# Moving the decay factors, the first norm and the mixer transposes to other places in the instruction order

**Trace summary.** The page is one execution under the profiler, slowest core; times in us unless marked ns, Lnnn a source line. Parts: engine busy times, 40 slices in busy tenths (PEclk is TensorE's granted clock), DMA queues, the critical chain, the costliest instruction groups (busy, mean ns, idle before and its releaser), DMA issues.

```text
span 10280.8 us, 133203 instructions; the slowest of 8 cores (10199.5 to 10280.8 us)
## 1 busy us (share of the span) xinstructions
PE 5845.7 (57%) x43468; PEld 4447.5 (43%) x43468; DVE 3469.9 (34%) x6807; ACT 2847.3 (28%) x5886; POOL 1887.6 (18%) x2409
## 2 busy tenths in 40 slices
PE   6055565565656555666665655656555555556434
PEld 6034444444444444444444444444444444444323
DVE  0033433333333343333333343333333334333022
ACT  0022222323323223223223223233223322323112
POOL 0111122212121112211111112211212111222111
PEclk9966667777666667676666667677776767777666
DMA  6912222222322222222322222222322222223323
GB/s 159 163 53 72 77 87 91 95 87 99 94 76 83 72 77 87 92 95 91 108 71 78 70 76 89 91 99 87 108 85 78 80 71 78 89 93 89 96 81 97
DMA packets 371651, 915.42 MB, mean 89 GB/s; under 512 B 103072, under 2 KB 158752, under 8 KB 370848
## 3 DMA queue, kind: packets, MB, share of 16 engines
q1 hardware_dynamic: 309472, 879.20, 26.6%
q0 software_dynamic: 61504, 27.71, 2.5%
HBM read 868.57 MB, written 65.91 MB: 91 GB/s over the span
## 4 chain that ended last, share of the span: by engine, by line
PE 38%; DVE 20%; ACT 14%; issue 12%; DMA 10%; POOL 6%; DVEq 1%; ACTq 0%; POOLq 0%; SPq 0%
PE pb L230 38%; DVE cacc L230 6%; DMA wring<-wd_s 3%; POOL small L230 2%; DVE Yb L230 2%; POOL t L230 2%; ACT em L230 2%; ACT Pb L230 2%; DVE small L230 2%; DVE scb L230 2%; ACT xn_bf L230 1%; DMA wring<-wu_s 1%; DMA cctx<-sconv 1%; DVE R L230 1%; DVE kn L230 1%
## 5 line engine op out<-in xcount | busy, mean ns | idle before, releaser
L230 PE MATMUL pb<-ffTt,wring 128*128 128x256 bf16 (+1 forms) x8704 | 1080.9, 289 | 402.8 <-POOL ffTt L230 339.8
L230 PE MATMUL pb<-h2T,wring 128*128 128x256 bf16 (+1 forms) x8704 | 1066.3, 284 | 238.7 <-DMA wring<-wu_s 119.9
L230 PEld LDWEIGHTS pb<-ffTt,wring 128*128 128x128 bf16 x8704 | 878.3, 105 | 585.1 <-issue 438.0
L230 PEld LDWEIGHTS pb<-h2T,wring 128*128 128x128 bf16 x8704 | 856.8, 103 | 444.5 <-issue 319.5
L230 POOL TENSOR_TENSOR ffTt<-fft 128x256 bf16<-128x256 f32 (+1 forms) x1088 | 674.3, 620 | 1552.3 <-ACT fft L230 1472.2
L230 DVE SCALAR_TENSOR_TENSOR cacc<-R,cw,cacc 128x256 f32<-128x256 f32 (+1 forms) x1224 | 730.1, 597 | 133.1 <-DVE cacc L230 6.0
L230 DVE TENSOR_TENSOR xg<-pb,xg 128x512 f32<-128x512 f32 x264 | 170.5, 687 | 1756.4 <-PE pb L230 1756.4
L230 POOL TENSOR_TENSOR small<-small,misc 128x16 f32<-128x16 f32 (+1 forms) x132 | 259.6, 1966 | 2300.3 <-DVE small L230 2300.3
L230 ACT ACTIVATE yT<-pb,modT 128x256 f32<-128x256 f32 (+1 forms) x544 | 224.8, 464 | 1593.1 <-PE pb L230 1593.1
L230 PE MATMUL pb<-win_sb,hT 128*128 128x512 bf16 (+1 forms) x2640 | 568.6, 374 | 28.2 <-DVE S L230 11.9
L230 PE MATMUL pb<-identb,xn_bf 128*128 128x128 bf16 x1056 | 133.6, 306 | 718.1 <-ACT xn_bf L230 714.0
(11 more groups left out here) (159 smaller groups left out, 9296.1 us busy)
## 6 DMA issues: line engine op xcount, KB each, us to landing
wring<-wu_s SPq DMA_DIRECT2D x544, 512.0 KB, 4.3
wring<-wd_s SPq DMA_DIRECT2D x544, 512.0 KB, 4.3
wring<-wa_s SPq DMA_DIRECT2D x204, 512.0 KB, 3.4
wring<-wo_s SPq DMA_DIRECT2D x136, 512.0 KB, 6.0
xg<-xp SPq DMA_DIRECT2D x64, 512.0 KB, 4.3
y_p<-xg SPq DMA_DIRECT2D x64, 512.0 KB, 3.2
xg<-w_mod SPq DMA_DIRECT2D x24, 1024.0 KB, 5.9
wring<-w_up POOLq DMA_DIRECT2D x16, 512.0 KB, 9.5
```

The source lines that it names most:

```text
L230: return P.add(eng, lambda e: getattr(e, meth)(*a, **kw), reads=reads, writes=writes)
```

**Starting point.**

- time, median of 2 runs: 10230.26 us (10230.11 to 10230.41)
- the profiled execution, its own time / span of its slowest core: 10282.33 / 10280.8 us
- busy: PE, PEld, DVE, ACT, POOL: 57%, 43%, 34%, 28%, 18%
- chain that ended last, by engine: PE 38%, DVE 20%, ACT 14%, issue 12%, DMA 10%, POOL 6%
- one group, 4950 to 5250 us: PE busy, mean granted clock: 175.5 us, 0.64
- tail and next front, 4950 to 5085: PE busy 85.1 of 135, clock 0.69
- down projection, 5085 to 5127: PE busy 38.5 of 42, clock 0.78
- first body, 5127 to 5179: PE busy 19.7 of 52, clock 0.54
- projection of tile 1, 5179 to 5190: PE busy 10.6 of 11, clock 0.74
- second body, 5190 to 5250: PE busy 21.6 of 60, clock 0.51
- start of the next tail, 5250 to 5310: PE busy 34.5 of 60, clock 0.63
- POOL scales the four decay blocks of tile 1 (t<-cst,sc): from 5196.14 to 5199.70 us

**Task.**

```python
sh1, sc1, g1, sh2, sc2, g2 = modulation(c, w_mod, b_mod)
h = rmsnorm(x, norm1_g) * (1 + sc1) + sh1
proj = h @ w_in
# group A: causal conv (width 4) + SiLU, l2norm of q and k, gated delta rule in chunks
g = -exp(a_log) * softplus(proj[..., AA:QB] + dt_bias)      # log decay
gc = cumsum(g); decay = exp(gc[:, None] - gc[None, :])      # lower triangle
# group B: RMS-normed q and k, softmax over a band of the 8 chunks before, relative bias
x = x + g1 * (concatenate([o_a, o_b]) @ w_out)
h = rmsnorm(x, norm2_g) * (1 + sc2) + sh2
x = x + g2 * (square(relu(h @ w_up)) @ w_down)
```

**Patch.**

- The decay factors of a tile (`gU`, four matmuls, `Exp`, two masks) leave `gdn_tile` and become `gdn_decay`: for tile 0 it is called in the front, behind the gate columns; for tile 1 ahead of `tile_front(1)`. The small scales `sc2` get two dependency handles, `SCA` and `SCB`, in place of one. (`SCB` is also the name of the attention score buffers' list, defined further down, and that later definition is the one in force.)
- Norms write their discarded squares into `xn_bf` and no longer into `em`.
- Norm 1 of both tiles of the next group moves from its front to between `tile_front(1)` and the second body; `load_x` of that group moves to the start of this one.
- `tile_back(0)` moves into the second body, ahead of its fourth round.
- Three steps of the next front run before the tail starts, then two for each step of the tail.
- Of the two squares in each block of the up projection, the first goes to DVE, the second stays on POOL.

```diff
-            E("act", "activation", [XG[sl][ti]], SQL + [SMN], out=sq[:], in_=xt, func=AF.Square, accum_out=smn[:, 0:1])
+            E("act", "activation", [XG[sl][ti]], [XN, SMN], out=xn_bf[:], in_=xt, func=AF.Square, accum_out=smn[:, 0:1])
...
+        def gdn_decay(ti):
+            SC = SCA[ti]
...
+            for h in range(4):
+                E("pool", "tensor_scalar", [SC, CST], [GU], out=gU[:, h * 128:(h + 1) * 128], in0=UPi, scalar1=sc2[:, ti, 12 + h:13 + h], scalar2=None, op0=ALU.mult)
+            for h in range(4):
+                E("pe", "matmul", [GU, CST], PBK[GC], pbk[GC][:, h * 128:(h + 1) * 128], lhsT=gU[:, h * 128:(h + 1) * 128], rhs=LOWs, start=True, stop=True)
+            E("act", "activation", PBK[GC], [ESB], out=Esb, in_=pbk[GC][:], func=AF.Exp)
...
             E("act", "activation", PBK[bank], SCg, out=sc2[:, 0:ntl, 16:28], in_=pbk[bank][:, 0:ntl * 12].rearrange("p (t c) -> p t c", t=ntl), func=AF.Exp)
+            gdn_decay(0)
             yield
...
             while alive:
+                rnd += 1
+                if hook is not None and rnd == hook[0]:
+                    hook[1]()
+                    hook = None
...
-                    E("pool", "tensor_tensor", [FFT[fs]], [FFB], out=ffT(f, 0, N), in0=fft[fs][:, 0:N], in1=fft[fs][:, 0:N], op=ALU.mult)
+                    E("dve" if s2 == 0 else "pool", "tensor_tensor", [FFT[fs]], [FFB], out=ffT(f, 0, N), in0=fft[fs][:, 0:N], in1=fft[fs][:, 0:N], op=ALU.mult)
...
-            for ti in range(ntl):
-                tseq = t0 + ti
-                if ti > 0:
-                    tile_front(b, ti, tseq, bprojs[ti], is_sample, sidx, nkf)
-                    tile_back(ti - 1)
-                tile_body(b, ti, tseq, 4 if is_sample else tseq, slot_of, is_sample, sidx, nkf)
             if can_pipe(g):
                 Gn = groups[g + 1]
                 load_x(g + 1, Gn["b"], Gn["t0"], Gn["ntl"], False, 0)
+            for ti in range(ntl):
+                tseq = t0 + ti
+                hook = None
+                if ti > 0:
+                    gdn_decay(ti)
+                    tile_front(b, ti, tseq, bprojs[ti], is_sample, sidx, nkf)
+                    hook = (4, lambda ti=ti: tile_back(ti - 1))
+                    if ti == ntl - 1 and can_pipe(g):
+                        Gn = groups[g + 1]
+                        for tj in range(Gn["ntl"]):
+                            norm_to_hT((g + 1) % 2, tj, 0, Gn["b"])
+                        early_norm[g + 1] = True
+                tile_body(b, ti, tseq, 4 if is_sample else tseq, slot_of, is_sample, sidx, nkf, hook)
...
                 fg = front_gen(g + 1)
                 ta = fa = True
+                for _ in range(3):
+                    fa = fa and step(fg)
                 while ta or fa:
                     if ta:
                         ta = step(tg)
-                    if fa:
-                        fa = step(fg)
+                    for _ in range(2):
+                        fa = fa and step(fg)
```

More of the change, by code:

```diff
@@ L269, in build_nc @@
         gsil2 = [sb("gsil%d" % i, [128, 512], F32) for i in range(2)]; GSIL2 = [Buf("gsil%d" % i) for i in range(2)]
-        sc2 = sb("sc2", [128, 2, 48], F32); SC2 = [Buf("sc2_0"), Buf("sc2_1")]
+        sc2 = sb("sc2", [128, 2, 48], F32); SCA = [Buf("sca_0"), Buf("sca_1")]; SCB = [Buf("scb_0"), Buf("scb_1")]
         small = sb("small", [128, 128], F32); SMG = Buf("smallg"); SMA = Buf("smalla")
@@ L466, in build_nc, with bc4 @@
         pool_banks.remove(PV)
+        def gdn_decay(ti):
+            SC = SCA[ti]
+            def bc4(c):
+                return ap3(sc2, 128, [[1, 4], [0, 128]], off=ti * 48 + c)
+            for h in range(4):
[3 more added lines that the diff above has]
+            E("act", "activation", PBK[GC], [ESB], out=Esb, in_=pbk[GC][:], func=AF.Exp)
+            E("dve", "tensor_tensor", [ESB, CST], [ESB], out=Esb.rearrange("p (h e) -> p h e", h=4), in0=Esb.rearrange("p (h e) -> p h e", h=4),
+              in1=ap3(cst, 128, [[0, 4], [1, 128]], off=3 * 128), op=ALU.mult)
+            E("pool", "tensor_tensor", [SC, CST], [MBB], out=MBt.rearrange("p (h e) -> p h e", h=4), in0=ap3(cst, 128, [[0, 4], [1, 128]], off=2 * 128),
+              in1=bc4(36), op=ALU.mult)
         def gdn_tile(b, ti, is_sample):
@@ L477, in gdn_tile @@
             MIXA = MIXA2[ti]
-            SC = SC2[ti]
+            SC = SCA[ti]
+            SCK = SCB[ti]
             def bc4(c):
@@ L484, in bcs @@
                 return ap3(small, 128, [[1, 4], [0, 128]], off=c)
[L485 to L493, removed]
             for h in range(4):
@@ L500, in gdn_tile @@
             for i, c in enumerate((4, 28, 32)):
-                E("dve", "tensor_tensor", PBK[TR] + [SC], [KN3], out=kn3[:, i, :].rearrange("p (h e) -> p h e", h=4), in0=kt3, in1=bc4(c), op=ALU.mult)
+                E("dve", "tensor_tensor", PBK[TR] + [SCK], [KN3], out=kn3[:, i, :].rearrange("p (h e) -> p h e", h=4), in0=kt3, in1=bc4(c), op=ALU.mult)
             E("dve", "tensor_tensor", PBK[TR] + [SC], [VBT], out=vbt[:].rearrange("p (h e) -> p h e", h=4), in0=vt3, in1=bc4(8), op=ALU.mult)
@@ L593, in gdn_tile @@
             E("dve", "tensor_reduce", [T1], [SMG], out=small[:, 44:48], in_=t1[:].rearrange("p (h e) -> p h e", h=4), axis=AX.X, op=ALU.add)
-            E("dve", "tensor_tensor", [SC], [SMG], out=small[:, 60:64], in0=rq, in1=rq, op=ALU.mult)
+            E("dve", "tensor_tensor", [SCK], [SMG], out=small[:, 60:64], in0=rq, in1=rq, op=ALU.mult)
             E("dve", "tensor_tensor", [SMG], [SMG], out=small[:, 60:64], in0=small[:, 60:64], in1=small[:, 44:48], op=ALU.mult)
@@ L597, in gdn_tile @@
             E("pool", "tensor_tensor", [SMG, MISC], [SMG], out=small[:, 60:64], in0=small[:, 60:64], in1=ap3(misc, 128, [[0, 4]]), op=ALU.pow)
-            E("dve", "tensor_tensor", [SMG, SC], [SMG], out=small[:, 48:52], in0=small[:, 60:64], in1=rq, op=ALU.mult)
+            E("dve", "tensor_tensor", [SMG, SCK], [SMG], out=small[:, 48:52], in0=small[:, 60:64], in1=rq, op=ALU.mult)
             E("dve", "tensor_tensor", [OT, SMG], [OT], out=ot[:].rearrange("p (h e) -> p h e", h=4), in0=ot[:].rearrange("p (h e) -> p h e", h=4), in1=bcs(48), op=ALU.mult)
@@ L679, in build_nc @@
         ginfo = {}
+        early_norm = {}
         def run_group(g, b, t0, ntl, is_sample, sidx, nkf):
@@ L683, in run_group @@
             N = 128 * ntl
-            for ti in range(ntl):
-                norm_to_hT(sl, ti, 0, b)
-                yield
+            if not early_norm.get(g):
+                for ti in range(ntl):
+                    norm_to_hT(sl, ti, 0, b)
+                    yield
             HTg = HT[0:ntl]
-            SCg = SC2[0:ntl]
+            SCg = SCA[0:ntl]
+            SCBg = SCB[0:ntl]
             bank = next_full()
@@ L706, in run_group @@
                 for i, lh in enumerate((UPi, LOWs, ones)):
-                    E("pe", "matmul", [SC2[ti], CST], PBK[bank], pbk[bank][:, ti * 12 + i * 4: ti * 12 + (i + 1) * 4], lhsT=lh, rhs=sc2[:, ti, 12:16], start=True, stop=True)
+                    E("pe", "matmul", [SCA[ti], CST], PBK[bank], pbk[bank][:, ti * 12 + i * 4: ti * 12 + (i + 1) * 4], lhsT=lh, rhs=sc2[:, ti, 12:16], start=True, stop=True)
             E("act", "activation", PBK[bank], SCg, out=sc2[:, 0:ntl, 16:28], in_=pbk[bank][:, 0:ntl * 12].rearrange("p (t c) -> p t c", t=ntl), func=AF.Exp)
+            gdn_decay(0)
             yield
@@ L760, in run_group @@
                     E("pe", "matmul", [SQT, ONB], PBK[bank], pbk[bank][:, ti * 8 + j: ti * 8 + j + 1], lhsT=sqT[:, j, ti * 128:(ti + 1) * 128], rhs=onesb[:, 0:1], start=True, stop=True)
[L761 to L766, removed]
+            E("dve", "tensor_scalar", PBK[bank], SCBg, out=sc2[:, 0:ntl, 0:8], in0=pbk[bank][:, 0:ntl * 8].rearrange("p (t c) -> p t c", t=ntl), scalar1=EPS, scalar2=None, op0=ALU.add)
+            E("pool", "tensor_tensor", SCBg + [MISC], SCBg, out=sc2[:, 0:ntl, 0:8], in0=sc2[:, 0:ntl, 0:8], in1=ap3(misc, 128, [[0, ntl], [0, 8]]), op=ALU.pow)
+            E("dve", "tensor_scalar", SCBg, SCBg, out=sc2[:, 0:ntl, 0:4], in0=sc2[:, 0:ntl, 0:4], scalar1=128.0 ** -0.5, scalar2=None, op0=ALU.mult)
+            E("dve", "tensor_tensor", SCg + SCBg, SCBg, out=sc2[:, 0:ntl, 28:32], in0=sc2[:, 0:ntl, 4:8], in1=sc2[:, 0:ntl, 8:12], op=ALU.mult)
+            E("dve", "tensor_tensor", SCg + SCBg, SCBg, out=sc2[:, 0:ntl, 28:32], in0=sc2[:, 0:ntl, 28:32], in1=sc2[:, 0:ntl, 16:20], op=ALU.mult)
+            E("dve", "tensor_tensor", SCg + SCBg, SCBg, out=sc2[:, 0:ntl, 32:36], in0=sc2[:, 0:ntl, 4:8], in1=sc2[:, 0:ntl, 20:24], op=ALU.mult)
         def finish_conv_ctx(b, N, last, is_sample, sidx):
@@ L793, in tile_front, with tile_body @@
                 P.stores.append(P.add("sp", lambda e: e.dma_start(out=vb_p[b, r0:r0 + 128, :], in_=bsb[:, 1024:1536]), reads=[BSB[2]], dma_buf=BSB[2]))
-        def tile_body(b, ti, tseq, tglob, slot_of, is_sample, sidx, n_keep_from):
```

(8 more changed lines are left out.)

**After the run.** The edit cost 7.7% of the run time.

| | before | after |
|---|---|---|
| median | 10257.56 us (10 runs, 10219.3 to 10377.47) | 11018.28 us (11 runs, 10979.33 to 11124.16) |
| profiled execution / span of its slowest core | 10282.33 / 10280.8 us | 10979.33 / 10977.8 us |
| busy PE, DVE, ACT, POOL (us) | 5845.7, 3469.9, 2847.3, 1887.6 | 5481.8, 3552.9, 2901.2, 1508.6 |

Ratio 1.0767 (95% interval 1.0725 to 1.0809): slower by 7.7%. TensorE was busy for 364 us less in a span 697 us longer.

What follows compares the result with a forecast made beforehand. Small dependent steps bound the two bodies, and TensorE nearly bounds only the tail, at a density-dependent clock. Per group -4 + 24 - 15 = +5 us, less about 1, times 32: +128, about 10350 us, range 10080 to 10620.

Steps and rivals of the forecast that it cites:

- 4 us off the first body's head: First body: the decay chain leaves its head, where DVE waited 4.3 us for the Exp; minus 4 us.
- 23 to 24 on the second's side: Second body, with what is added ahead of it: 11.7 + 16 - 4 = +23 to +24 us.
- 11.7 for the late projection: Ahead of the second body: the projection stands behind gdn_decay(1), which waits for POOL, and starts 11.7 us late.
- 16 for the norms: Ahead of the second body's attention squares on ACT: two norms come first and add 16 to 17 us.
- 4 off the head: Second body's head: DVE no longer waits 4.3 us for the Exp of the decay; minus 4 us.
- the later `tile_back`: Taken off the net of +5 us a group: less about 1 us for the later tile_back.
- the tail, -15 us: Tail: norms out, earlier convolution and the vanishing ffTt wait, against a new gap of some 20 us; minus 15 us.
- the credit for norms, earlier convolution and the wait for `ffTt`: Tail: two norms out, convolution some 50 us sooner, ffTt wait of 10 us a group nearly gone.
- a new gap ahead of the up projections: Tail: some 20 us in which convolution and second norms alternate on DVE and ACT with little for TensorE.
- The wait for `ffTt`: Ahead of the down projection: 340 us over 34 groups, 10 us each, should nearly go.
- The feared slow clock: Tail: new gap lowers the up projections' clock, tail gives back only 5 us; +14 x 32, 10680 us; slower overall 0.32.

**Why the prediction was wrong.**

A group is a first body, a stretch between the bodies (from the last matmul of the first to the attention squares of the second), a second body and a tail (output, up and down projections, with the front of the next group in between). All figures are us per group, averaged over 31 groups of a trace.

**The main cause.** What was put between the two bodies is 21.6 of the 21.9 us that a group lost: that stretch grew from 11.8 to 33.4 us. In it, the decay matmuls of tile 1 stand in TensorE's order ahead of a projection that used to run under the end of the first body; moving that one call behind the projection brought the stretch down to 25.0 us and the whole from 1.077 to 1.040 of the kernel before. The two norms of the next group, chains from ACT over POOL and TensorE back to ACT or DVE, stand ahead of the second body's attention; taking them out there brought it to 21.2 us, and 3.9 us more in the body's head. With both undone, and the interleaving of tail and front too, it was 12.2.

**Right: between the bodies.** The prediction took 4 us off the first body's head (measured 4.1) and put 23 to 24 on the second's side: 11.7 for the late projection (11.4 in the group read), 16 for the norms (12.2 and 3.9 measured), 4 off the head. Measured between the bodies and in the second head: +21.6 and 0. The second body behind its head grew by 2.6 besides, where the prediction had 1 us saved by the later `tile_back` (the transposes of tile 0's mixer output), so that the sum of 24.2 agrees partly by luck. That transpose and its copy fall into the second body, which stayed at 50.6 us with norms, decay, interleaving and squares undone; `tile_back` is its likeliest cause but was not moved by itself.

**Wrong: the tail, -15 us where +2.0 was measured.** This is the step that failed: the credit for norms, earlier convolution and the wait for `ffTt`. The prediction charged some 20 us for a new gap ahead of the up projections, in which convolution and second norms leave little for TensorE. The gap is there, 80.9 us to the first up projection for 59.7: +21.2, with what the norms gave up there already taken off. A net of -15 beside it needs some 35 us of savings (an estimate from its own terms); the stretches behind gave 16.5 (up projections, 60.7 to 44.2) and 2.8 (to the next body), 19.3. The miss of 17 us a group is 540 us over 32, most of the 668 us by which 10350 missed 11018. TensorE at the second norms of the tail, in the kernel before:

```profile
5295.43 1.01 PE L230 MATMUL pb<-identb,xn_bf 128*128 128x128 bf16 x8 [4.27 <-ACT xn_bf L230]
...
5304.18 1.01 PE L230 MATMUL pb<-identb,xn_bf 128*128 128x128 bf16 x8 [4.33 <-ACT xn_bf L230]
```

and in the kernel after:

```profile
5355.08 1.01 PE L230 MATMUL pb<-identb,xn_bf 128*128 128x128 bf16 x8 [10.23 <-ACT xn_bf L230]
...
5369.20 1.01 PE L230 MATMUL pb<-identb,xn_bf 128*128 128x128 bf16 x8 [13.12 <-DVE cacc L230]
```

**Where the tail's gain went.** The norms out of the tail are worth 11.5 us (164.3 to 152.8, with one to one interleaving and all squares on POOL in both kernels). The interleaving of two to one together with the split of the squares takes 9.1 (152.8 to 161.9). The parts of the change that were never undone take 4.3 (160.0 to 164.3; 6.5 against the faster cores of the kernel before), as much as the early decay of tile 0 saves in the first head. That decay is the likeliest cause: in the tail of the kernel after, its matmuls hold TensorE for 5.4 us, 3.58 of them waiting for POOL. It was not moved by itself. The sum is +1.9. The prediction gave the split of the squares no term at all; it costs 9 to 12 us a group as soon as convolution steps run one to one beside the up projections.

**A wrong length that did no harm.** The prediction gave the tail of the kernel before as 177 us and the group as about 300, from a stretch that began at 4950 us; the second body ended at 4964.2. This row of the kernel before shows the 14.2 us that were body, with the low clock and the few matmuls of one:

```profile
4950.00:4964.20 14.20, 3.62 (x28) 2.67 (x28) 6.47 (x14) 2.39 (x5) 2.04 (x4) 0.50 0.35 123
4964.20:5127.30 163.10, 120.08 (x817) 89.24 (x818) 43.80 (x95) 49.92 (x118) 26.40 (x42) 0.73 0.39 127
```

The mean tail was 160.0 and the group 286.4. The forecast is a sum of differences, so the slip does not enter it. That 177 - 15 = 162 met the 161.9 of the tail after is chance: one error covers the other.

**The wait for `ffTt`.** The prediction counted TensorE's wait for POOL's squares ahead of the down projection, 10 us a group, as time to be won. That it would go was right, 339.8 us for POOL down to 78.1 over the whole kernel, but it set nothing. With the squares on POOL and one to one interleaving it is 350.4 us and the tail is the shortest of all, 152.8; with the squares on POOL and two to one it is 83.0 and the tail 160.9.

**The feared slow clock.** The strongest way to slower that was named, a tail with a low clock, did not happen: the granted clock of the tail rose from 0.73 to 0.81 in the group read. The time came out slower than that case's 10680 us all the same, since the tail gave back nothing where that case had 5 us.

**What to carry to other kernels.**

Work moved earlier in an in-order program is free only if nothing that used to run stands behind it in the same queue: ask of each engine what waits behind the moved instruction and when its last input comes, and put it behind independent work (here one swapped line was worth 8 us a group). Half of an engine's work given to another that already closes a loop with a third can add a round trip to each turn of that loop (here 3.94 us a step for 3.03), even when both engines are half idle. A wait in a profile is worth its length only if nothing else paces the stretch: here it went and came back, 78 to 350 us, and the tail did not follow it. And check both ends of a stretch against instructions that begin and end it, and the period against the distance of the same instruction in two groups.

**What the runs showed of the hardware.**

VectorE's multiply-adds of the convolution, three of 128x256 f32 with two inputs in SBUF, took 2.12 us (median of 314) with POOL busy for at least half of their time in the kernel before, and 1.66 us with POOL idle, in the same kernel (median of 50) as in the kernel after (277). With half of the squares on POOL, and decay, norms and interleaving as before, they took 1.85 us (median of 365). On the page their sum fell from 730.1 to 600.2 us, 130 us over 34 groups or about 4 us a group, without a gain at the end. The Trainium skill, "SBUF — State Buffer", section "Who interferes with whom", says that a VectorE `tensor_tensor` with both inputs in SBUF contends with GpSimd's reads. The operation here is `scalar_tensor_tensor`, with two such inputs too, and its times go with POOL's activity in the same way; the runs show the price, 28% with two squares beside three multiply-adds, and not the port.

TensorE's 8704 matmuls of the down projection took 1080.9 us before and 995.4 after, the tail's TensorE 120.9 and 103.4 us in one group, at granted clocks of 0.73 and 0.81 (2.4 GHz is 1). Before, the tail began with output projections and 2 to 3 us of idle time between them at the norms; after, output and q/k/v projections follow each other there with gaps of about 1 us, and the long waits come together at the second norms. That the one gives the higher clock is not shown by a run of its own. TensorE's busy time fell while the kernel became slower, so it says nothing of the time by itself.
